# Differential attention: the two softmax halves combined in two parts of 512 and 640 keys

**Profile.** How to read it: one execution, slowest core, us unless ns; L and a number is a source line. 1 busy time by engine, 2 the same in 40 slices (tenths; PEclk the granted TensorE clock), 3 DMA queues, 4 the chain that set the end, 5 groups by cost and what they waited for, 6 DMA issues and landing times. The chain is left out here.

```text
span 2672.0 us, 36090 instructions
## 1 busy us (share of the span) xinstructions
PE 2377.9 (89%) x14669; PEld 2299.1 (86%) x14669; DVE 1119.9 (42%) x1232; ACT 819.1 (31%) x1343; POOL 379.3 (14%) x126
## 2 busy tenths in 40 slices
PE   6899999677599879999989999978888888896996
PEld 1899999677599879999989999978787778786996
DVE  2533232188521162323310111128878788875112
ACT  2311221233221130000011221226766666664110
POOL 0200000233010123233210000002212112200110
PEclk9999999788799889999999999989999999998998
DMA  6333332433532232233332322232221122205223
GB/s 267 145 141 138 116 138 92 162 124 135 219 116 91 96 117 79 88 103 85 92 107 71 106 95 85 76 129 76 93 94 63 40 84 93 75 19 216 100 92 160
DMA packets 88621, 295.20 MB, mean 110 GB/s; under 512 B 9024, under 2 KB 35904, under 8 KB 80080
## 3 DMA queue, kind: packets, MB, share of 16 engines
q1 hardware_dynamic: 86944, 286.64, 30.6%
q10 hardware_dynamic: 1584, 7.21, 0.7%
HBM read 202.04 MB, written 91.79 MB: 110 GB/s over the span
## 5 line engine op out<-in xcount | busy, mean ns | idle before, releaser
L432 PE MATMUL p_ps<-p_h_hi,p_w_hi 128*128 128x384 f32 x1920 | 439.2, 336 | 33.6 <-DVE p_h_lo L514 33.6
L432 PE MATMUL p_ps<-p_h_lo,p_w_hi 128*128 128x384 f32 x1920 | 437.6, 335 | 0.0
L432 PE MATMUL p_ps<-p_h_hi,p_w_lo 128*128 128x384 f32 x1920 | 437.3, 335 | 0.0
L432 PEld LDWEIGHTS p_ps<-p_h_hi,p_w_hi 128*128 128x128 f32 x1920 | 343.9, 189 | 37.1 <-issue 28.5
L432 PEld LDWEIGHTS p_ps<-p_h_lo,p_w_hi 128*128 128x128 f32 x1920 | 344.1, 189 | 0.0
L432 PEld LDWEIGHTS p_ps<-p_h_hi,p_w_lo 128*128 128x128 f32 x1920 | 343.7, 189 | 0.0
L503 DVE TENSOR_TENSOR p_w_lo<-p_w_raw,p_w_hi 128x2048 fp32r<-128x2048 f32 x48 | 114.7, 2389 | 455.1 <-ACT p_w_hi L458 455.1
L1039 PE MATMUL o_ps<-o_y_hi,o_w_hi 128*128 128x384 f32 x768 | 177.1, 338 | 34.0 <-DVE o_w_lo L1093 29.9
L458 ACT CAST p_w_hi<-p_w_raw 128x2048 fp32r<-128x2048 f32 x48 | 91.5, 1906 | 363.0 <-PE p_ps L432 362.8
L495 ACT ACTIVATE p_stage<-p_ps 128x1152 f32<-128x1152 f32 x48 | 54.5, 1135 | 479.8 <-PE p_ps L432 479.8
L569 DVE SCALAR_TENSOR_TENSOR p_xs<-p_ps,p_cs 128x1152 f32<-128x1152 f32 x64 | 83.9, 1352 | 274.9 <-PE p_ps L432 274.9
(11 more groups left out here) (199 smaller groups left out, 4073.7 us busy)
## 6 DMA issues: line engine op xcount, KB each, us to landing
p_w_raw<-w_in_dram SPq DMA_DIRECT2D x48, 1024.0 KB, 6.6
g_dram<-p_stage SPq DMA_DIRECT2D x32, 576.0 KB, 2.7
o_w_raw<-w_out_dram SPq DMA_DIRECT2D x32, 512.0 KB, 4.1
u_dram<-p_stage SPq DMA_DIRECT2D x16, 576.0 KB, 3.0
f_u_raw<-u_dram SPq DMA_DIRECT2D x8, 1152.0 KB, 9.6
f_g<-g_dram SPq DMA_DIRECT2D x8, 1152.0 KB, 7.6
y_dram<-f_y SPq DMA_DIRECT2D x8, 1152.0 KB, 5.2
x_dram<-o_x_new SPq DMA_DIRECT2D x16, 576.0 KB, 4.9
```

The costliest lines, as they stand in the source:

```text
L432: mm = pe.matmul(ps[:, 4 * b + c, 0:CH], a, x[:, c * CH:(c + 1) * CH], start=(d == 0 and j == 0), stop=(d == DT - 1 and j == 2))
```

**Old kernel.**

| quantity | value |
|---|---|
| time, median of 3 runs | 2671.71 us (2671.5 to 2678.09) |
| span of the profiled execution | 2672.0 us |
| PE (TensorE) busy in the span | 2377.9 us, 89% |
| DVE (VectorE) busy | 1119.9 us, 42% |
| ACT (ScalarE) busy | 819.1 us, 31% |
| POOL (GpSimd) busy | 379.3 us, 14% |
| 1790 to 2430 us, in the attention stage: PE / DVE / ACT / POOL busy | 547.6 / 501.2 / 418.1 / 124.1 of 640 us |

**Task.**

```python
s = jnp.einsum('bqhcd,bkhcd->cbhqk', qi, k).astype(jnp.float32) * scale
p = jax.nn.softmax(s, axis=-1)
a = (p[0] - lam * p[1]).astype(v.dtype)
return jnp.einsum('bhqk,bkhv->bqhv', a, v)
```

**Change tried.**

`combine` gets an argument `part`. A full step combines keys 0 to 511 first (the four tiles of the first group of transposes) and keys 512 to 1151 second; a short step has one part. Each part adds one to the semaphore `combined`. On VectorE part 0 stands ahead of `low_half(back, 2)`, part 1 behind it. On TensorE `turn(…, 0)` waits for part 0 and `turn(…, 1)` for part 1.

```diff
+        def parts(m):
+
+            return [slice(0, P)] if m % TT == TT - 1 else [slice(0, 4 * P), slice(4 * P, KEYS)]
+
+        parts_before = [0]
+        for m in range(STEPS):
+            parts_before.append(parts_before[-1] + len(parts(m)))
+        PARTS = parts_before[-1]
...
-                    if n == 0:
-                        pe.wait_ge(combined, STEPS * i + m + 1)
-
+                    if n < 2:
+                        pe.wait_ge(combined, PARTS * i + parts_before[m] + min(n + 1, len(parts(m))))
                     pe.wait_ge(at_lo_done, GROUPS * i + before[m] + n + 1)
...
-                def combine(at_step):
-
-                    if at_step is None:
+                def combine(at_step, part):
+
+                    if at_step is None or part >= len(parts(at_step[1])):
                         return
                     i, m = at_step
                     s, n = m % 2, STEPS * i + m + 1
-                    width = KEYS if m % TT < TT - 1 else P
+                    keys = parts(m)[part]
                     dve.wait_ge(ratio_done, n)
-                    dve.scalar_tensor_tensor(e[:, s, 0, 0:width], e[:, s, 1, 0:width], ratio[:, s:s + 1],
-                                             e[:, s, 0, 0:width], ALU.mult, ALU.add).then_inc(combined, 1)
+                    dve.scalar_tensor_tensor(e[:, s, 0, keys], e[:, s, 1, keys], ratio[:, s:s + 1],
+                                             e[:, s, 0, keys], ALU.mult, ALU.add).then_inc(combined, 1)
...
                 maximum(ahead, 0)
+                combine(now, 0)
                 low_half(back, 2)
-                combine(now)
+                combine(now, 1)
```

**Forecast.** The prediction took TensorE, working nearly all the time, to bound the attention stage; losses of 56 and 8 us less 6 us back made 58 us, less about 3 us for overlap, giving 2727 us, between 2698 and 2750 us.

**After the run.** New time over old: 1.0277, so slower.

The changed kernel takes 2746.61 us (median of 4 runs, 2745.16 to 2755.73) against 2672.94 us for the kernel before in the same comparison: a ratio of 1.0277 (95% interval 1.0258 to 1.0297), 73.7 us slower. The profiled execution has a span of 2743.2 us. Code lines of the attention stage have numbers 11 lower in the new file: the combination is L1555, the low half L1532, the product with V L1357, the transposes L1335.

What follows compares the result with a forecast made beforehand.

Steps and rivals of the forecast that it cites:

- GpSimd holds the combination: VectorE, attention stage: a combination with both inputs in SBUF gets nowhere until GpSimd's subtraction ends, then ends 1.22 us later.
- The transposes start 1.6 us later in each of 35 steps, 56 us: Steps with GpSimd at work, five in each of seven heads: late low half delays TensorE's transposes, 1.6 us each, 56 us lost.
- About 0.3 us in each of 29 other steps, 8 us: About 29 other steps: low half comes 0.63 us later against 0.35 us of slack, 0.3 us each, 8 us lost.
- 6 us back, where the step before has a single group: Eight steps after a one-group step: no low half delayed, TensorE's wait shrinks by some 0.8 us each, 6 us back.
- the overlap: On VectorE: overlap of neighbouring instructions takes about 3 us off the summed loss.
- The strongest other case: Low half hidden behind TensorE's queue: 41 waits shorten by 0.78 us each, 32 us less, 2640 us; faster by over 0.3%: chance 0.05.

**Why the prediction was right, and where its sum was short.**

The prediction said 2727 us, slower, between 2698 and 2750; measured were 2746.6 us. The main cause is the order on VectorE. The 512-key part of the combination was put ahead of the small subtraction that makes the last group's low half. TensorE needs that low half before it can finish the product with V and go on to the next scores, so in 48 of the 64 full steps TensorE is idle in a new place: 98.7 us in all. The wait for the combination, 54.0 us in the kernel before, shrank to 5.8 us. Below, the blocks of a head are counted from 0; GpSimd is at work in blocks 1 to 4 (Q and K of the next head) and 6 (V), and not at all during the last head. Step lengths are those of the profiled executions; together the steps grew by 74.2 us. With both parts put behind the low half, and all else as changed, the kernel took 2672.75 us against 2676.27 us for the kernel before: nothing of the loss is left. The measured time lies near the upper end of the range, so some terms were too small; they are taken one by one.

**GpSimd holds the combination: right.** The prediction read from one step that a combination with both inputs in SBUF stands still until GpSimd's subtraction ends and then takes 1.22 us. The changed kernel shows the same: a 512-key part that started at 2185.74 under a GpSimd subtraction ending at 2187.63 ended 0.54 us after it, as was computed, and under the 5.6 us subtraction for V the part took up to 5.49 us. With GpSimd's work for six heads cut to 32 columns, in both kernels, the change cost 34.7 us instead of 73.7. Per head that is 3.6 us without GpSimd (34.7 less the 9.6 of the first head, under which GpSimd still worked in full, and the 3.7 of the last, over six) and 10.1 us with it (74.2 less 3.7, over seven). So some 29 us (8 x 3.6) are the low half's own delay and some 45 us (7 x 6.5) come from the hold, what the clock lost in these steps (below) included. The Trainium skill says the same in "SBUF — State Buffer", section "SBUF: two separate sides": VectorE and GpSimd share one port pair as an exclusive lock, held for a whole instruction; a VectorE instruction with two SBUF inputs needs it as well, against a GpSimd instruction that reads SBUF, as these subtractions do. The traces agree: the combination ended 1.22 us after GpSimd under subtractions of 2.64 us (with the undivided combination ahead of the low half), 2.96 us and 5.66 us (both in the kernel before) alike, and the low half that reads PSUM took 0.28 us, undisturbed.

**The transposes start 1.6 us later in each of 35 steps, 56 us: right as a mechanism, too small as a term.** In blocks 2 to 4 a step grew by 1.55 us, as predicted (after an idle time of 1.94 us TensorE took 2.03 us from the low half to the transposes; the prediction had 2.09). The other 14 steps grew by more: block 1 by 2.9 us, block 6 by 3.2 us, of which 1.3 us came back in block 7, so that blocks 6 and 7 together grew by 1.9 us. All 35 together, with that return, cost 66.3 us (32.7 + 20.3 + 22.5 - 9.2). In block 1 the term left out TensorE's clock. Busy time by stretch in the changed kernel (stretch, length, busy us of PE, PEld, DVE, ACT, POOL with instruction counts, granted clock, DMA share, GB/s), around the idle time of a block 3 and then around that of a block 1:

```profile
2186.00:2188.00 2.00, 0.49 (x5) 0.28 (x3) 2.00 (x1) 1.18 (x2) 1.63 (x1) 1.00 0.95 392
2188.00:2190.00 2.00, 1.57 (x10) 1.57 (x11) 1.17 (x3) 0.86 (x3) 0.00 (x0) 1.00 0.11 44
2254.00:2256.00 2.00, 1.45 (x7) 1.45 (x8) 1.29 (x3) 0.76 (x3) 0.00 (x0) 0.80 0.55 124
2256.00:2258.00 2.00, 2.00 (x9) 1.91 (x8) 0.18 (x2) 0.78 (x3) 0.00 (x0) 0.50 0.43 171
```

The column to read is the one of 1.00, 0.80 and 0.50 behind POOL's: 2.4 GHz is 1.00, 1.2 GHz is 0.50. In the block 1 step TensorE had been idle for 2.05 us and then did its score matmuls at half clock. Timeline of the same step (L1357 is the product with V, L1532 the low half, L1321 the scores, L1335 the transposes), and behind the dots block 1 of the first head of the same kernel:

```profile
2254.55 0.38 PE L1357 MATMUL a_ps<-a_v_hi,a_at_hi 128*128 128x256 f32 x1 [2.05 <-DVE a_at_lo L1532]
...
2255.82 1.16 PE L1321 MATMUL a_ps<-a_k_lo,a_q_hi 128*128 128x384 f32 x3
2256.78 1.16 PE L1321 MATMUL a_ps<-a_k_hi,a_q_lo 128*128 128x384 f32 x3
2257.74 1.02 PE L1335 MATMUL a_ps<-ident,a_e 128*128 128x128 f32 x4
...
1805.17 0.39 PE L1357 MATMUL a_ps<-a_v_hi,a_at_hi 128*128 128x256 f32 x1 [2.04 <-DVE a_at_lo L1532]
...
1806.16 0.68 PE L1321 MATMUL a_ps<-a_k_lo,a_q_hi 128*128 128x384 f32 x3
1806.68 0.68 PE L1321 MATMUL a_ps<-a_k_hi,a_q_lo 128*128 128x384 f32 x3
1807.21 0.60 PE L1335 MATMUL a_ps<-ident,a_e 128*128 128x128 f32 x4
```

A group of three score matmuls takes 0.96 us at half clock instead of 0.52, and it is 3.19 us from the low half to the transposes instead of 2.03 or 2.04. In the first head the granted clock stayed at 1.00 through block 1 (1799.98 to 1810.14 us), after an idle time of 2.04 us, and the step took 10.16 us; in four other heads it fell, after 2.04 or 2.05 us, and the step took 11.51 to 11.53 us. In the two heads left block 1 is long in both kernels (12.6 and 12.9 us before, 16.1 us after) and the clock fell in both. The kernel before went through the same block of the head shown at full clock:

```profile
2205.00:2207.00 2.00, 1.80 (x11) 1.48 (x10) 2.00 (x1) 1.62 (x6) 1.14 (x1) 1.00 0.00 0
2207.00:2209.00 2.00, 1.59 (x11) 1.60 (x12) 1.97 (x4) 1.34 (x3) 0.00 (x0) 1.00 0.81 226
```

That the lower clock is what block 1 lost beyond 1.55 us is read from the traces; no run took the clock away by itself.

Block 6 is another case, for there the clock fell in every head of both kernels. Busy time and clock around block 6 of one head, in the kernel before and then in the changed one, and below them TensorE's first work after its long idle time, in the same order:

```profile
2092.00:2100.00 8.00, 6.43 (x33) 6.03 (x34) 5.15 (x11) 3.44 (x8) 0.00 (x0) 0.57 0.01 2
2125.00:2133.00 8.00, 5.38 (x21) 5.04 (x21) 4.86 (x6) 2.22 (x7) 1.73 (x1) 0.57 0.00 0
```

```profile
2093.23 1.11 PE L1346 MATMUL a_ps<-ident,a_e 128*128 128x128 f32 x4 [3.60 <-DVE a_e L1566]
2127.54 0.58 PE L1357 MATMUL a_ps<-a_v_hi,a_at_hi 128*128 128x256 f32 x1 [5.01 <-DVE a_at_lo L1532]
```

The mean clock of the 8 us is 0.57 in both. In the kernel before block 6 of this head ended at 2096.22, so the slow stretch reached into block 7; in the changed kernel it ended within block 6, which ended at 2134.21. That fits the 1.3 us that came back in block 7. Both blocks together lost 1.9 us where 1.6 us were predicted.

**About 0.3 us in each of 29 other steps, 8 us: right in size.** Seven of them are block 7 and stand in the sum above with what came back; the others took 7.8 us (2.5 in block 5, 3.7 in the last head, 1.6 in block 8). The delay of a middle step is 0.35 us in block 5 (8.08 to 8.43 us) and 0.58 us in the last head (7.90 to 8.48 us). TensorE had no idle time in either of them in the kernel before, and why they differ no run shows.

**6 us back, where the step before has a single group: wrong.** In these eight steps no low half is delayed, and TensorE's wait for the combination did shrink, but the steps kept their length: 6.94 us before and after in seven of eight, 7.10 to 7.28 us in the first. Timeline of such a step in the kernel before, then in the changed one:

```profile
2114.46 1.41 DVE L1566 SCALAR_TENSOR_TENSOR a_e<-a_e,a_ratio 128x1152 f32<-128x1152 f32 x1
...
2116.94 0.16 DVE L1575 TENSOR_TENSOR a_ofac<-a_orstd,a_linv 128x1 f32<-128x1 f32 x1 [1.07 <-ACT a_orstd L1463]
2117.02 1.35 DVE L1532 TENSOR_REDUCE a_nmax<-a_ps 128x1 f32<-128x1152 f32 x1
```

```profile
2151.38 1.54 DVE L1555 SCALAR_TENSOR_TENSOR a_e<-a_e,a_ratio 128x512 f32<-128x512 f32 x2
2153.86 0.16 DVE L1564 TENSOR_TENSOR a_ofac<-a_orstd,a_linv 128x1 f32<-128x1 f32 x1 [0.94 <-ACT a_orstd L1452]
2153.94 1.35 DVE L1521 TENSOR_REDUCE a_nmax<-a_ps 128x1 f32<-128x1152 f32 x1
```

Behind the combination VectorE waits for ScalarE's inverse root, and the next maximum starts 2.56 us after the combination's start in both kernels. TensorE was not what set these steps' length.

In sum the terms were 56, 8 and -6 us, and 3 taken off for overlap: 55 us. Measured were 66.3, 7.8 and 0.2 us, 74.2 us before rounding. Of the 19 us between them some 9 lie in block 1, with the lower clock, 6 in the eight steps that gave nothing back and 2 in blocks 6 and 7; the overlap shows as 1.55 us in place of 1.6 in blocks 2 to 4, 1 us in all and not 3. The strongest other case, the late low half hidden behind TensorE's queue and the time at 2640 us, did not come about: a low half that came 0.66 us later already cost 0.35 us or more a step.

**What to carry to other kernels.**

Before an instruction is moved forward in an engine's fixed queue, look at what it is put ahead of and how much slack that one has: here 0.35 us of slack, read from one step, met a delay of 0.66 us in a quiet step, and with GpSimd at work TensorE was idle some 2 us for it. A long average of an instruction (2.42 us against 1.41) can be a wait that it spends inside itself; splitting it does not shorten that wait but passes it on to whatever now stands behind the first piece. A wait that shrinks is a gain only if the engine that answers next is free to answer sooner: with the two parts left behind the low half, the split took 23.5 us off one wait, gave 13.5 us back in the next, and left 0.16% in the time.

**What the runs showed of the hardware.**

Idle times of TensorE of some 2 us stood before falls of its granted clock from 1.00 (2.4 GHz) to 0.50 (1.2 GHz), but their length alone does not tell whether it falls. Blocks of a head are counted from 0, as above. In the changed kernel block 1 had an idle time of 2.04 or 2.05 us in seven heads: the clock stayed at 1.00 in the first of them and fell in the other six. In the same kernel block 4 had idle times of 2.30 to 2.38 us in all seven, and the clock fell in none. With the undivided combination ahead of the low half one idle time of 2.61 us left the following score matmuls at full speed, 0.52 us apart, while the mean clock of the stage fell from 0.96 to 0.90. So a change that adds idle time to TensorE may cost more than that idle time: here 9.4 us in block 1 (20.3 us less 7 x 1.55).
